# More rows of expert gathers beside the convolution steps and the last Fourier products of layer 1's sample mixer

### What does this kernel compute?

```python
def odd_mixer(h, p):
    proj = h @ p['w_in']
    f, g_b, g_c, hv = jnp.split(proj, [512, 1024, 1536], axis=-1)
    ff = jnp.fft.fft2(f.reshape(b, t, 4, 128), axes=(1, 3), norm='ortho').real
    sd = g_b * depthwise_conv(g_c * hv, p['short_w'])          # 3 taps
    return jnp.concatenate([ff.reshape(b, t, 512), sd], axis=-1) @ p['w_out']

def peer(h, wq, keys, u_tab, v_tab):                           # blocks of 128 tokens
    q = (xb @ wq).reshape(n, 8, 2, 128)
    s = jnp.einsum('nhpd,hpkd->nhpk', q, keys)
    ...                                                        # top 16 of each half, top 16 of the 256 sums
    gate = jax.nn.softmax(fv, axis=-1)
    act = jax.nn.gelu(jnp.einsum('nhkd,nd->nhk', jnp.take(u_tab, eidx, axis=0), xb))
    return jnp.einsum('nhk,nhkd->nd', gate * act, jnp.take(v_tab, eidx, axis=0))
```

### What was edited?

In the rates of layer 1's sample mixer, `cv` goes from 4 to 8 and `ff` from 1 to 2.

```diff
-         (1, SMP): {"early": 4, "norm": 1, "f": 2, "f_end": 4, "cv": 4, "cv_end": 4, "Y": 1, "ff": 1, "out": (1, 2),
+         (1, SMP): {"early": 4, "norm": 1, "f": 2, "f_end": 4, "cv": 8, "cv_end": 4, "Y": 1, "ff": 2, "out": (1, 2),
                     "norm2": (1, 1), "slice": (2, 4)}}
```

### What did one profiled run look like?

How to read it: one execution, slowest core, us unless ns; L and a number is a source line. 1 busy time by engine, 2 the same in 40 slices (tenths; PEclk the granted TensorE clock), 3 DMA queues, 4 the chain that set the end, 5 groups by cost and what they waited for, 6 DMA issues and landing times.

```text
span 4357.1 us, 39744 instructions
## 1 busy us (share of the span) xinstructions
PE 2206.3 (51%) x11310; PEld 1059.5 (24%) x11310; DVE 2698.7 (62%) x6958; ACT 1070.8 (25%) x3555; POOL 2437.5 (56%) x2564
## 2 busy tenths in 40 slices
PE   6668556667834432334553487536943333333333
PEld 4545244334412200001440134304510000000000
DVE  3546847877455676666456744476557676766762
ACT  1132223232321222222133211222332212122221
POOL 0134535555454576676356633575467676677774
PEclk8879677678966755656776698767976555555556
DMA  9688888879999999999899978999999999999997
GB/s 293 197 286 304 297 310 301 324 273 378 374 371 387 383 409 405 408 409 406 307 398 404 409 279 327 368 409 399 361 378 409 409 408 398 403 403 401 406 405 297
DMA packets 576540, 1578.53 MB, mean 362 GB/s; under 512 B 49851, under 2 KB 237211, under 8 KB 576192
## 3 DMA queue, kind: packets, MB, share of 16 engines
q0 software_dynamic: 368640, 1342.34, 79.3%
q1 hardware_dynamic: 183594, 212.75, 14.4%
q10 hardware_dynamic: 24086, 20.92, 1.4%
HBM read 1549.63 MB, written 26.18 MB: 362 GB/s over the span
## 4 chain that ended last, share of the span: by engine, by line
DMA 31%; PE 19%; POOL 10%; issue 10%; DVE 9%; ACT 2%; SPq 2%; POOLq 0%; DVEq 0%; ACTq 0%
DMA v_ring<-in_peer_v_dram,idx_v 17%; PE ps_v L929 7%; PE ps_box L1013 7%; POOL v_ring L868 7%; DMA u_ring<-in_peer_u_dram,idx 5%; POOL u_ring L858 4%; DMA w_slots<-in_w_mod_dram 4%; DVE u_ring L1720 3%; DMA w_slots<-in_w_out_odd_dram 2%; DMA w_slots<-in_peer_keys_dram 2%; PE ps_box L1166 1%; SPq L461 1%; DMA w_slots<-in_w_in_odd_dram 1%; PE ps_box L970 1%; DMA xa<-XM 1%
## 5 line engine op out<-in xcount | busy, mean ns | idle before, releaser
L1720 DVE CUSTOM_DVE_ANT_0 u_ring<-u_ring,h_cur 128x1024 f32<-128x1024 f32 x1280 | 1532.7, 1217 | 635.0 <-DMA u_ring<-in_peer_u_dram,idx 618.4
L858 POOL DMA_INDIRECT u_ring<-in_peer_u_dram,idx x1280 | 1216.3, 950 | 1073.0 <-DVE act_v L1720 543.9
L929 PE MATMUL ps_v<-v_ring,w_diag 128*32 128x512 f32 x5120 | 1006.1, 925 | 1491.5 <-DMA v_ring<-in_peer_v_dram,idx_v 1333.9
L868 POOL DMA_INDIRECT v_ring<-in_peer_v_dram,idx_v x1280 | 1221.0, 954 | 827.6 <-PE ps_v L929 467.4
L929 PEld LDWEIGHTS ps_v<-v_ring,w_diag 128*32 128x32 f32 x5120 | 194.5, 146 | 2216.0 <-issue 1568.7
L1013 PE MATMUL ps_box<-HT,w_slots 128*128 128x128 f32 (+2 forms) x1728 | 475.0, 438 | 50.0 <-DMA w_slots<-in_w_in_odd_dram 21.1
L1310 ACT ACTIVATE w_v<-w_tok 32x4 f32<-32x4 f32 x1280 | 265.5, 207 | 831.8 <-DVE w_tok L1778 799.2
L1013 PEld LDWEIGHTS ps_box<-HT,w_slots 128*128 128x128 f32 x1728 | 293.8, 214 | 234.6 <-issue 140.1
L1320 ACT ACTIVATE idx_v<-idx 32x4 uint32<-32x4 uint32 x1280 | 265.5, 207 | 244.1 <-PE ps_v L929 221.4
L1326 ACT ACT_TABLE_LOAD x79 | 101.4, 1283 | 359.2 <-DVE act_v L1720 353.9
L1729 DVE TENSOR_TENSOR w_diag<-w_v,eye 128x128 f32<-128x128 f32 x320 | 92.3, 289 | 144.8 <-ACT w_v L1310 128.3
(11 more groups left out here) (192 smaller groups left out, 2329.3 us busy)
## 6 DMA issues: line engine op xcount, KB each, us to landing
w_slots<-in_peer_wq_dram SPq DMA_DIRECT2D x48, 1024.0 KB, 11.0
w_slots<-in_w_mod_dram SPq DMA_DIRECT2D x34, 1024.0 KB, 15.5
u_ring<-in_peer_u_dram,idx POOLq DMA_INDIRECT x1280, 12.3
v_ring<-in_peer_v_dram,idx_v POOLq DMA_INDIRECT x1280, 12.2
w_slots<-in_w_in_odd_dram SPq DMA_DIRECT2D x16, 1024.0 KB, 21.5
w_slots<-in_w_out_odd_dram SPq DMA_DIRECT2D x12, 1024.0 KB, 21.0
v_ring<-in_w_mod_dram SPq DMA_DIRECT2D x11, 1024.0 KB, 11.8
s_buf<-sc ACTq DMA_DIRECT2D x78, 128.0 KB, 6.2
```

The lines of the kernel that those rows point to most:

```text
L858: pool.indirect_dma_start(out=u_ring[:, k % NU, :], out_offset=None, in_=u_rows, in_offset=bass.IndirectOffsetOnAxis(ap=idx[:, h % 2, k:k ...
L868: pool.indirect_dma_start(out=v_ring[:, k % NV, :], out_offset=None, in_=v_rows, in_offset=bass.IndirectOffsetOnAxis(ap=idx_v[:, h % 2, k: ...
L929: last = nc.tensor.matmul(ps_v[QUARTER * q:QUARTER * q + QUARTER, 512 * half:512 * half + 512], w_diag[:, c % GROUPS, q, :], v_ring[:, (r ...
L1720: nc.vector.tensor_tensor_reduce(u_ring[:, k % NU, :], u_ring[:, k % NU, :], h_cur[:, :], 1.0, 0.0, ALU.mult, ALU.add, act_v[:, h % 2, k:k ...
```

### How fast was the old version?

| what | value |
|---|---|
| median of 3 runs | 4354.5 us (4351.75 to 4359.26) |
| profiled execution, its own time | 4358.95 us |
| span of its trace | 4357.1 us |
| PE, DVE, ACT, POOL busy | 2206.3, 2698.7, 1070.8, 2437.5 us |
| gathers (queue q0) | 2560 issues, 1342.34 MB |
| all DMA | 1578.53 MB, mean 362 GB/s |

### What was predicted before the run?

The prediction took gathers to bound the rows behind the scores and TensorE the convolution steps. Unused DMA time of 35 us, less 11 us for holes, left a gain of 24 us: 4331 us, between 4310 and 4353 us.

### Did it help?

The kernel now needs 0.63% less time.

| | before | after |
|---|---|---|
| median, same chips | 4356.88 us (4351.75 to 4360.05, 4 runs) | 4328.42 us (4325.04 to 4342.83, 4 runs) |
| profiled execution, its own time | 4358.95 us | 4342.83 us |
| span of its trace | 4357.1 us | 4341.0 us |

The ratio is 0.9937, with a 95% interval of 0.9915 to 0.996: faster by 17 to 37 us, 28.5 us between the medians.

A forecast was written before the change was run, and what follows sets the result against it.

The forecast's parts named there:

- Two limits: gathers behind the scores, TensorE beside the convolution steps: Segment 5: gathers bind behind the scores at 408 GB/s; TensorE binds beside convolution steps, busy all 20 us of four windows.
- The stretch behind the scores gets 51 us shorter: Rows behind the scores: 20 rows leave, each two gathers taking 2.57 us at 408 GB/s, so 51 us less.
- The mixer's stretch gets at least 16 us longer, 27 us by the forecast: Mixer's stretch: takes up at most about 35 of the 51 us for nothing, grows by at least the other 16 us.
- The convolution steps hold their new rows, the gate steps get bound by the DMA: Mixer: 8 rows, 20.6 us of gathers, fit beside a 28.1 us convolution pair; gate steps, half as long, become DMA-bound.
- 35 us can be filled, all of it beside the convolution steps, less 11 us of holes: Four windows beside convolution steps: 35 us of unused DMA time bounds the gain; 11 us comes off for unfilled holes.
- The holes are waits of TensorE for VectorE's top-16, in a denser place: Groups of rows on TensorE wait for VectorE's top-16, 10.9 us once before, now in a denser place; 11 us taken off.
- The strongest way to the other side: Mixer: late dense steps, lower clock, weights queued behind gathers; growth above 51 us, 65 giving 4368 us; chance of slower 0.10.

### Why was the prediction right, and where it was not?

A row here is one gather of `u` lines and one of `v` lines, and a group is the four rows of `v` lines that TensorE adds up at a time. The main cause of the gain: the change moves gathers out of a stretch that they bound into stretches in which the DMA had time unused. From the mixer's projections to the end of the segment that unused time was 67 us before and is 40 us after, counted against the 409 GB/s that the DMA moves ahead of the mixer; the stage (here from row 15 of segment 5 to row 15 of segment 6) got 28.0 us shorter and the kernel 28.5 us, ratio 0.9937 (0.9915 to 0.996). Two experiments show that it is where the rows stand, and not how many are left behind the scores. With the same 20 rows put ahead of the mixer, where the DMA already moved 409 GB/s, the kernel took 4356.54 us, ratio 1.0. With 7 of 8 products of a projection left out of each convolution step, so that less DMA time stood unused there, the change was worth 10.6 us in that stage in place of 28.0, and 18.3 us between the medians (4337.53 and 4319.2 us) in place of 28.5.

Step by step:

- *Two limits: gathers behind the scores, TensorE beside the convolution steps.* Right. With TensorE's steps shortened the projections went from 142 to 118 us with the same gathers, at 362 in place of 303 GB/s.
- *The stretch behind the scores gets 51 us shorter.* Right: the end of the last score to row 127 was 99.7 us and is 47.2 us, 52.5 less for 20 rows.
- *The mixer's stretch gets at least 16 us longer, 27 us by the forecast.* Right, and a little less than forecast. It took 296.0 us from the first projection to the last score and takes 320.2 us, 24.2 more. The difference of the two, 28.3 us, is the gain; the forecast was 24.
- *The convolution steps hold their new rows, the gate steps get bound by the DMA.* Right: TensorE went through the first two convolution steps with a group of rows behind each and no wait, and around the gate steps it waited once for 9.80 us on a gather of `v` lines. The first two gate steps had no DMA time to give before the change either, 399 GB/s.
- *35 us can be filled, all of it beside the convolution steps, less 11 us of holes.* This is the step that failed, in two terms that nearly cancel: beside the projections 24 us were forecast and only 13 us were filled (36.8 to 24.2). And the prediction left out the output projection, the norm and the scores, where 25.5 us stood unused and 13 us of them were filled (to 12.2). That the total came so near the forecast is luck to this extent.
- *The holes are waits of TensorE for VectorE's top-16, in a denser place.* Wrong: from the first projection to the output projection these waits fell from 13.4 to 6.1 us, and waits for gathers of `v` lines came in their place, 21.7 us where there were none.

Why the projections filled so little: of the 20 rows only 8, 20.6 us of gathers, were moved beside the four convolution steps, which take two more rows each, so this change could not have filled all of the 35 us. In the two stretches of convolution steps 29 us stood unused before and 18 us after. The DMA moved 8.9 MB more in them, 21.8 us at 409 GB/s, and they got 10 us longer. Part of that length is the rows' own work on TensorE, which the forecast put at nothing. From the first projection to the output projection TensorE's stretch grew by 33.5 us. Five more groups of rows stand in it. Added up from the timeline, the groups took 37 us in place of 21, the waits 29 in place of 15, and the dense steps 3 us more. A group that TensorE reaches without a wait took 1.92 us, so the five alone are 9.6 us; two of them stand in the stretches of convolution steps, the others around the gate steps and beside the Fourier products. What stays unused beside the convolution steps goes with a full ring: GpSimd waits there for VectorE to free a place of the `u` ring, up to 11.2 us at a time, 44.0 us in all the projections (52.8 before). No run separates these terms.

After a wait a group took up to 3.64 us: the granted clock was 0.74 in the 20 us window with the wait of 9.80 us, and 1.00 in the two windows of the first convolution steps, where TensorE was busy all the time, that is, between the levels of 1.2 and 2.4 GHz and at the higher one. The Trainium skill (TensorE: Matmul & The Clock Gate, Part 1: The HAM clock gate) says the same of the direction: the throttled state is the default and activity releases it.

Why the output projection and scores filled so much: the doubled rate beside the last Fourier products puts a group of rows behind the last of them. It frees four places of the `v` ring just as the output projection starts, and the DMA moves 354 GB/s in it where it moved 226. With that rate alone changed, four rows moved, the stage was 13.1 us shorter and the kernel took 4349.64 us, ratio 0.9976 (0.9962 to 0.999). Part of it may be that the scores fall on other rows: with four rows put ahead of the mixer in place, so that output projection and scores fall on the same row numbers, the stage was 5.6 us shorter and the kernel was not faster (4358.04 against 4357.27 us). That leaves 7.5 us to the rows beside the Fourier products. Unchanged stages vary by up to 5.1 us from trace to trace, so whether place gives anything stays open. The rate beside the convolution and gate steps alone shortened the stage by 22.6 us, while the medians give 4341.28 against 4357.11 us, ratio 0.9969 (0.9957 to 0.9982), at most 19 us. The two single effects add up to 35.7 us by the stage's length and to 24 by the ratios, so the split of the 28 us between them is good to several us only. The one trace of the kernel before may be part of that: its output projection took 23 us with a 3.83 us wait for weights, and 16 us without one in two other kernels with the same rates beside it.

The strongest way to the other side, a lower clock and weights late behind gathers, is there but small: the granted clock of the projections went from 0.96 to 0.93, and TensorE's longest wait for a slice of the output weights from 3.8 to 7.8 us. It would have had to cost over 51 us.

### What carries over to other kernels?

When one resource is full in one stretch and idle in another, count its idle time in every stretch between the two, also in those whose code is not changed: half of this gain came from the stretches just behind the change. Add what the moved work costs the engine that binds the new stretch, here 1.9 us of TensorE for each four rows, and count how many of the moved rows really stand beside the steps that have time to give: here 8 of 20 beside the convolution steps. In these traces a full ring gave the DMA no new gather for 9 to 11 us beside a long step, so look whether a release stands just ahead of that step.

### What did the runs show that was not expected?

- The DMA of one core moved 409 GB/s from HBM to the on-chip memory in long stretches of gathers, and up to 416 in a window of 20 us. The Trainium skill (DMA: Bandwidth & Descriptors, Where 436 GB/s comes from) puts the HBM limit of one core at about 358 GB/s, half of what the stack gives its two cores, lets it bind such transfers, and puts the fabric's ceiling at 435. Here, with one core at work, the measured rate lies above the first and below the second, and the measurement decides.
- With the same order of work up to segment 5, the eight traces reached its row 15 between 2450.1 and 2464.4 us. This spread of 14 us is half of the effect under study, and a distance between two events of the same trace is free of it. Such a distance varies as well: over the unchanged stages of layer 1 by 0.4 to 5.1 us.
